# Another order of loads, score units, evacuations and casts in a two-layer decoder trunk

**Trace summary.** The page is one execution under the profiler, slowest core; times in us unless marked ns, Lnnn a source line. Parts: engine busy times, 40 slices in busy tenths (PEclk is TensorE's granted clock), DMA queues, the critical chain, the costliest instruction groups (busy, mean ns, idle before and its releaser), DMA issues.

```text
span 2685.8 us, 47635 instructions; the slowest of 8 cores (2657.9 to 2685.8 us)
## 1 busy us (share of the span) xinstructions
PE 2254.5 (84%) x14844; PEld 1136.6 (42%) x14844; DVE 1761.7 (66%) x3168; ACT 1217.2 (45%) x1872; POOL 550.5 (20%) x1045
## 2 busy tenths in 40 slices
PE   5984444666777699999999798898998989999999
PEld 3543312434444444444444343443443434444444
DVE  2768898878766543556656676676775773665557
ACT  2656787878777624311112543343443456111210
POOL 1542343322333300000000122222222220000000
PEclk9986555878889899999999899999999999999999
DMA  7312301333335392121242034647356464112203
GB/s 144 121 57 63 81 15 32 64 63 63 64 64 89 55 205 42 32 33 32 32 63 55 26 116 135 142 126 181 108 134 144 126 143 70 32 32 33 47 1 130
DMA packets 114898, 214.64 MB, mean 80 GB/s; under 512 B 8832, under 2 KB 47232, under 8 KB 114656
## 3 DMA queue, kind: packets, MB, share of 16 engines
q0 software_dynamic: 57536, 98.36, 21.9%
q1 hardware_dynamic: 57120, 113.23, 13.1%
HBM read 252.37 MB, written 49.17 MB: 112 GB/s over the span
## 4 chain that ended last, share of the span: by engine, by line
PE 67%; issue 10%; DVE 8%; ACT 6%; DMA 5%; POOL 3%; DVEq 0%; ACTq 0%; POOLq 0%; SPq 0%
PE psall L1439 17%; PE psall L1465 16%; PE psall L1797 8%; PE psall L1901 4%; PE psall L1776 3%; DMA Wg<-w_ret_in 3%; PE psall L1332 2%; PE psall L385 2%; PE psall L758 2%; PE psall L735 2%; ACT junk L961 2%; PE psall L736 1%; ACT pT L922 1%; DMA stb<-st_in 1%; DVE stb L2126 1%
## 5 line engine op out<-in xcount | busy, mean ns | idle before, releaser
L1465 PE MATMUL psall<-W,U 128*128 128x512 bf16 (+1 forms) x2176 | 462.5, 379 | 0.0
L1439 PE MATMUL psall<-HQ,W 128*128 128x512 bf16 (+1 forms) x2560 | 461.9, 343 | 0.2 <-ACT R L1502 0.2
L1558 DVE SCALAR_TENSOR_TENSOR x<-psall,nrs,x 128x512 f32<-128x512 f32 (+1 forms) x544 | 404.2, 750 | 55.4 <-DVE x L1558 4.2
L1502 ACT ACTIVATE R<-psall 128x512 bf16<-128x512 f32 (+1 forms) x320 | 160.8, 521 | 612.5 <-PE psall L1439 611.3
L1537 DVE TENSOR_TENSOR U<-R 128x512 bf16<-128x512 bf16 (+1 forms) x320 | 116.2, 377 | 334.9 <-ACT R L1502 334.8
L1439 PEld LDWEIGHTS psall<-HQ,W 128*128 128x128 bf16 x2560 | 216.4, 98 | 248.5 <-issue 8.5
L1465 PEld LDWEIGHTS psall<-W,U 128*128 128x128 bf16 (+1 forms) x2176 | 204.6, 99 | 245.3 <-issue 7.2
L1134 DVE TENSOR_SCALAR_CACHE_REDUCE junk<-acc,b_mid 128x640 bf16<-128x640 f32 (+6 forms) x168 | 237.3, 1413 | 32.4 <-POOL b_mid L1006 11.7
L961 ACT ACTIVATE junk<-acc,b_mid 128x768 bf16<-128x768 f32 (+6 forms) x168 | 228.7, 1362 | 37.9 <-POOL b_mid L1016 22.1
L758 PE MATMUL psall<-Vall,pT 128*128 128x129 bf16 x1088 | 96.3, 236 | 84.1 <-ACT pT L922 60.9
L922 ACT ACTIVATE pT<-psall 128x1024 bf16<-128x1024 f32 (+1 forms) x144 | 139.0, 970 | 42.6 <-PE psall L736 28.5
(11 more groups left out here) (292 smaller groups left out, 3629.6 us busy)
## 6 DMA issues: line engine op xcount, KB each, us to landing
stb<-st_in SPq DMA_DIRECT2D x64, 512.0 KB, 4.9
r_s<-stb SPq DMA_DIRECT2D x64, 512.0 KB, 3.1
W<-w_mlp_in POOLq DMA_DIRECT2D x16, 1024.0 KB, 15.0
W<-w_mlp_out POOLq DMA_DIRECT2D x16, 1024.0 KB, 10.9
xs<-x_p SPq DMA_DIRECT2D x16, 512.0 KB, 4.9
x<-x_p SPq DMA_DIRECT2D x16, 512.0 KB, 9.4
RT<-rot SPq DMA_DIRECT2D x16, 512.0 KB, 6.7
y_p<-x SPq DMA_DIRECT2D x16, 512.0 KB, 2.6
```

The source lines that it names most:

```text
L1439: last = pe.matmul(k.ps[u % 4][:, 0:n], lhsT=k.W1[w1_slot(l, fg)][:, kc, ffc * 128:(ffc + 1) * 128], rhs=k.HQ[:, kc, t0:t0 + n], start=(kc ...
L1465: return pe.matmul(k.ps[4 + (fg * 34 + c * 2 + half) % 4][out_part(c, half), :], lhsT=k.U[fg % 2][:, j, cols(c)], rhs=k.W2[fg % 3][:, j, h ...
L1558: v.scalar_tensor_tensor(out=half_of(k, c, half), in0=k.ps[4 + u % 4][out_part(c, half), :], scalar=k.nrs[0:n, c:c + 1], in1=half_of(k, c, ...
```

**Old kernel.**

| | before |
|---|---|
| time, median of 3 runs | 2686.08 us (2682.55 to 2995.41) |
| the profiled execution: its time, its span | 2686.86 us, 2685.8 us |
| spans of the eight cores | 2657.9 to 2685.8 us |
| granted clock of the eight cores, mean | 0.916 to 0.924 |
| TensorE busy | 2254.5 us, 84% |
| VectorE busy | 1761.7 us, 66% |
| ScalarE busy | 1217.2 us, 45% |
| GpSimd busy | 550.5 us, 20% |

**Task.**

```python
for i in range(2):                         # x is (2048 prompt + 64 sample rows, 1024) on a core
    h = rms_norm(x, ln_mix[i])
    if i == 0:                             # sparse attention
        q, k, v, qi, ki, wi = split(h @ w_in)          # q, k are normed per head
        score = einsum('th,ths->ts', wi, relu(einsum('thd,sd->ths', qi, ki)))
        sel = top_k(where(causal, score, -inf), 256)   # one set of keys for each row
        m = softmax(q @ k[sel] * 128**-0.5 + rel_bias[t5_bucket(dist)]) @ v[sel] @ w_out
    else:                                  # retention, chunks of 128 rows, 4 heads
        att = (q @ k.T) * decay_mask
        o = att @ v + (q * q_decay) @ S;  S = chunk_decay * S + (k * k_decay).T @ v
        m = (rms(o) * silu(g)) @ w_out
    x = x + m
    x = x + square(relu(rms_norm(x, ln_mlp[i]) @ w1)) @ w2
```

**Change tried.** Five places get another order: the first loads; the scores ahead of the first search step; the range of the next pair at the end of a search; the banks of the transposes at the head of the second MLP; and the sample output, its sum and the sample casts in retention. In each search step VectorE does the sample index sum, then the score sums, and only then reads the turned keys (`k_evac`) and the sample values (`s_norm`).

```diff
 def proj_sp(k):
+    sp.dma_start(out=k.rb32[:], ...).then_inc(*E.bias_in[0].up(0))
+    sp.dma_start(out=k.r31[:], ...).then_inc(*E.bias_in[1].up(0))
     load(0)
     gain_load(k, 0)
     sp.dma_start(out=k.cst[:], in_=k.d_cst).then_inc(*E.cst_in.up(0))
-    sp.dma_start(out=k.rb32[:], ...).then_inc(*E.bias_in.up(0))
-    sp.dma_start(out=k.r31[:], ...).then_inc(*E.bias_in.up(1))
-    sp.dma_start(out=k.qkg[:], ...).then_inc(*E.bias_in.up(2))
+    sp.dma_start(out=k.qkg[:], ...).then_inc(*E.bias_in[2].up(0))
...
     for c in range(1, 4):
+        sp.wait_ge(*E.win_in[c](0))
         load(c)
 def proj_pool(k):
+    g.dma_start(out=k.oneh[:], in_=k.d_oneh).then_inc(*E.oneh_in.up(0))
     g.dma_start(out=k.Win[:, 0:2, :], ...).then_inc(*E.win_in[0].up(0))
-    g.dma_start(out=k.oneh[:], in_=k.d_oneh).then_inc(*E.oneh_in.up(0))
 def bias_dve(k):
-    v.wait_ge(*E.bias_in.last())
+    v.wait_ge(*E.bias_in[0](0))
+    v.wait_ge(*E.bias_in[1](0))
...
-    v.tensor_scalar(out=k.gqs[:], ...).then_inc(*E.p_gq.up(0))
     v.wait_ge(*E.cst_in(0))
     v.tensor_copy(out=k.identb[:], in_=k.identf).then_inc(*E.ident.up(0))
+    v.wait_ge(*E.bias_in[2](0))
+    v.tensor_scalar(out=k.gqs[:], ...).then_inc(*E.p_gq.up(0))
 def attn_pe(k):
-    for u in score_units(0):
-        score(u)
-    pe.wait_ge(*E.wix_in(0)); pe.wait_ge(*E.s_hts(0))
-    for kc in range(8):
-        last = pe.matmul(k.ps[1][0:NS, 0:324], lhsT=k.hTS[:, kc, :], rhs=k.Wix[:, kc, :], ...)
-    last.then_inc(*E.s_zi.up(0))
-    for u in score_units(1):
-        score(u)
+    for i, u in enumerate(score_units(0) + score_units(1)):
+        score(u)
+        if i == 2:
+            pe.wait_ge(*E.wix_in(0)); pe.wait_ge(*E.s_hts(0))
+        if 2 <= i < 10:
+            # the matmul kc = i - 2 of the eight above; s_zi after the last
...
-    pe.wait_ge(*E.s_qs.last())
     for n, it in SLOTS:
         gs = gslot(n, it)
+        if gs == 1:
+            pe.wait_ge(*E.s_qs.last())
 def attn_act(k):                      # count
-                act.wait_ge(*E.c_mid[0](n - 1, NBIS - 1))
+                act.wait_ge(*E.c_cnt[0](n - 1, NBIS - 1))
 def attn_pool(k):
-        if it == NBIS - 1 and n + 1 < NPH:
-            for b in PAIRS[n + 1]:
-                range_small(b)
+        if it in (21, 22) and n + 1 < NPH:
+            range_small(PAIRS[n + 1][it - 21])
 def attn_dve(k):
-    for u in score_units(0):
-        accumulate(u)
-    query_split()
-    for u in score_units(1):
+    for u in score_units(0) + score_units(1):
         accumulate(u)
     for b in PAIRS[1]:
         range_lo(b)
         range_mx(b)
-    query_evac()
     masks(0)
+    query_split()
     for n, it in SLOTS:
         count(n, it)
+        if gs == 0:
+            query_evac()
...
+        for u in x_begin(gs):
+            if u[0] == "i2":
+                index_sum(u[1])
+        for u in part(score_units(n + 1), it - 1, SCORE_SLOTS):
+            accumulate(u)
         for u in x_end(gs - 1):
             k_evac(u[1])
         for u in x_begin(gs):
-            index_sum(u[1]) if u[0] == "i2" else s_norm(u[1])
-        for u in part(score_units(n + 1), it - 1, SCORE_SLOTS):
-            accumulate(u)
+            if u[0] == "k3":
+                s_norm(u[1])
         flag(n, it)
-        if it >= 20 and n + 1 < NPH:
-            (range_lo if it % 2 == 0 else range_mx)(PAIRS[n + 1][(it - 20) // 2])
+        if it in (20, 21) and n + 1 < NPH:
+            range_lo(PAIRS[n + 1][it - 20])
+            range_mx(PAIRS[n + 1][it - 20])
 def mlp_pe(k, l):                     # gain_turn; mlp_act likewise takes bank 4 + c % 4
-        if c >= 10:
-            pe.wait_ge(*E.n_ev[3](c - 2))
+        if c >= 12:
+            pe.wait_ge(*E.n_ev[3](c - 4))
+        elif c >= 10:
+            pe.wait_ge(*E.r_res(3, 15, c - 10))
...
-        norm_pe(k, 3, c, 4 + c % 2)
+        norm_pe(k, 3, c, 4 + c % 4)
 def ret_pe(k):
+            if cc == 3:
+                sample_out(h, ti)
             sample_state(h, s)
...
-            if cc == 3:
-                sample_out(h, ti)
 def ret_act(k):
-        sample_cast(h, 0)
         vg_evac(h, 0)
         for s in range(16):
             square(h, s)
             state_cast(h, s)
+            sample_cast(h, s)
...
             if s < 15:
                 vg_evac(h, s + 1)
-                sample_cast(h, s + 1)
             og_evac(h, s)
 def ret_dve(k):
-            sample_state(h, s)
             if cc == 3:
                 sample_add(h, ti)
+            sample_state(h, s)
```

More of the change, by code:

```diff
@@ L208, in load @@
         sp.dma_start(out=k.xs[c % 4][0:rows(c), :], in_=src).then_inc(*E.x_in[c % 4].up(c))
+    sp.dma_start(out=k.rb32[:], in_=k.d_relb.rearrange("o (k h) -> (o k) h", h=8)).then_inc(*E.bias_in[0].up(0))
+    sp.dma_start(out=k.r31[:], in_=k.d_relb[:, 248:256].partition_broadcast(32)).then_inc(*E.bias_in[1].up(0))
     load(0)
@@ L212, in proj_sp @@
     sp.dma_start(out=k.cst[:], in_=k.d_cst).then_inc(*E.cst_in.up(0))
-    sp.dma_start(out=k.rb32[:], in_=k.d_relb.rearrange("o (k h) -> (o k) h", h=8)).then_inc(*E.bias_in.up(0))
-    sp.dma_start(out=k.r31[:], in_=k.d_relb[:, 248:256].partition_broadcast(32)).then_inc(*E.bias_in.up(1))
-    sp.dma_start(out=k.qkg[:], in_=k.d_qkg.partition_broadcast(128)).then_inc(*E.bias_in.up(2))
+    sp.dma_start(out=k.qkg[:], in_=k.d_qkg.partition_broadcast(128)).then_inc(*E.bias_in[2].up(0))
     sp.dma_start(out=k.PT[:], in_=k.d_ptab.partition_broadcast(128)).then_inc(*E.s_pt.up(0))
     for c in range(1, 4):
+        sp.wait_ge(*E.win_in[c](0))
         load(c)
@@ L308, in bias_dve @@
     v.tensor_tensor(out=k.rbl[:], in0=k.rbd[:], in1=k.rbh[:], op=ALU.subtract).then_inc(*E.bias_w.up(2))
-    v.tensor_scalar(out=k.gqs[:], in0=k.qkg[:, 0:128], scalar1=128.0 ** -0.5, scalar2=None, op0=ALU.mult).then_inc(*E.p_gq.up(0))
     v.wait_ge(*E.cst_in(0))
     v.tensor_copy(out=k.identb[:], in_=k.identf).then_inc(*E.ident.up(0))
+    v.wait_ge(*E.bias_in[2](0))
+    v.tensor_scalar(out=k.gqs[:], in0=k.qkg[:, 0:128], scalar1=128.0 ** -0.5, scalar2=None, op0=ALU.mult).then_inc(*E.p_gq.up(0))
     ch = k.dve_chain
@@ L858, in attn_pe @@
     last.then_inc(*E.s_ht.up(0))
-    for u in score_units(0):
+    for i, u in enumerate(score_units(0) + score_units(1)):
         score(u)
-    pe.wait_ge(*E.wix_in(0))
-    pe.wait_ge(*E.s_hts(0))
-    for kc in range(8):
-        last = pe.matmul(k.ps[1][0:NS, 0:324], lhsT=k.hTS[:, kc, :], rhs=k.Wix[:, kc, :], start=(kc == 0), stop=(kc == 7))
-    last.then_inc(*E.s_zi.up(0))
-    for u in score_units(1):
-        score(u)
+        if i == 2:
+            pe.wait_ge(*E.wix_in(0))
+            pe.wait_ge(*E.s_hts(0))
+        if 2 <= i < 10:
+            kc = i - 2
+            last = pe.matmul(k.ps[1][0:NS, 0:324], lhsT=k.hTS[:, kc, :], rhs=k.Wix[:, kc, :], start=(kc == 0), stop=(kc == 7))
+            if kc == 7:
+                last.then_inc(*E.s_zi.up(0))
     pe.wait_ge(*E.s_wr(0))
@@ L1504, in mlp_act @@
             for c in turn_groups(ti):
-                norm_evac(k, 3, c, 4 + c % 2)
+                norm_evac(k, 3, c, 4 + c % 4)
         if fg == 1 and u - 20 < NT:
@@ L2380, in projection_events @@
     E.gn_in = dma_event(nc, "gn_in", range(4))
-    E.bias_in = dma_event(nc, "bias_in", range(3))
+    E.bias_in = dma_slots(nc, "bias_in", [[0]] * 3)
     E.oneh_in = dma_event(nc, "oneh_in", [0])
```

**Estimate beforehand.** Matrix work was taken to fill most of the span, with engine waits mainly in attention. Terms summed to 39 us; after allowing for the slowest core and TensorE clock, 33 us came off, predicting 2653 us, range 2625 to 2685.

**After the run.** Run time went down by 0.53%.

The changed kernel took 2670.43 us (median of 6 runs, 2668.85 to 2674.03), the kernel before 2684.47 us. The ratio is 0.9947, 95% interval 0.9932 to 0.9962: 14.2 us less (0.0053 of 2684.47), where 33 us were forecast.

What follows compares the result with a forecast made beforehand.

Steps and rivals of the forecast that it cites:

- The bound: Whole kernel: MLPs and nearly all retention are matrix work left alone; the change acts where engines wait, mainly in attention.
- Sums ahead of keys and values: Search: sums done first fill VectorE's waits of 34.4 and 29.1 us; about a quarter reaches the end, 15 us.
- The opposite risk: Attention: 26 reads of keys and values behind two sums add up to 40 us; with late x rows, 2695 us.
- The range of the next pair: Search boundaries: the range is ready, where two counts waited 10.9 and 10.6 us; half of one comes back, 5 us.
- The loads: Start: the bias begins perhaps 10 us sooner, but first x rows queue behind weights, so only 4 us saved.
- the late rows of x: Start: x rows queue behind pieces of the weights; in the slower outcome this costs another 10 us.
- The query product between score units: Ahead of the search: VectorE's 7.43 us standstill for the query product is nearly hidden, 6 us saved.
- The sample sum in retention: Retention: TensorE no longer waits 10.0 us for the sample sum before a chunk's output; 8 us saved.
- a small loss: Retention: a little of the sample sum's gain is lost to casts that wait longer, leaving 8 us.
- The new banks of the last transposes: Head of the second MLP: new banks for the last transposes give 1 us.

**Why the prediction was wrong.**

The forecast was 33 us sooner, from a sum of 39; measured were 14.2 us. The main cause of the gain is one cast in retention; the main cause of the shortfall is the search, which was to give 20 us (15 for the order of VectorE's sums, 5 for the early range) and gave 1.7.

**The bound.** It was said that MLPs and retention are matrix work that the change leaves alone, and that attention is where engines wait on each other. The output projection and the first MLP indeed kept their time to 0.1 us, and so did the second MLP from its first down-projection on. Yet retention gave most: 10.6 of the 12.5 us by which the median core ended sooner in the profiled pair, about 6 us by the middle of three executions each. The search, where most waits are, gave the least for its waits.

**Sums ahead of keys and values: the step that failed.** The prediction priced VectorE's waits for TensorE, 34.4 and 29.1 us, at a quarter and expected 15 us. With this order alone in the kernel before, the search steps concerned took 475.5 us instead of 477.3, and the total ratio was 1.0000 (0.9989 to 1.0011). VectorE's five waits for keys, values, attention output and relu summed to 85.6 us before and to 84.2 us with it. Filling a wait was taken to be worth a quarter of it, without a look at what made TensorE late. In the stretch of pairs three to seven TensorE itself waited 119.3 us for ScalarE and only 26.4 us for VectorE, and with the sums first it still waited 115.0 us for ScalarE. So VectorE doing its sums in the meantime hardly makes TensorE less late; VectorE arrives sooner at its next meeting, and waits there. That ScalarE sets the pace is read from these waits; no run changed ScalarE's work. The opposite risk, that later reads of keys and values would cost 40 us, didn't come either.

**The range of the next pair: mis-sized.** 5 us were expected of six boundaries. Alone it saved 4.3 us in the search of the first two pairs and cost 1.6 us in the other five (ratio 0.9991, 0.9981 to 1.0001). In the later pairs the counts begin up to 4.4 us sooner, but the early minima and maxima lengthen step 20 by 0.4 to 1.9 us, and the third step after the boundary waits for TensorE by up to 2.5 us more. It is the same failure: an earlier VectorE doesn't move a later TensorE.

**The loads: the risk was named, the sign was wrong.** 4 us were expected from a bias that begins 10 us sooner, with a warning about the late rows of x. The bias began 12.6 us sooner, and the projection ended 3.8 us later. The first projection matmul came at 44.7 us instead of 41.3. Three loads of x waited for pieces of the weights. The first product needs row block 0 and the emptied banks of the bias, but in program order VectorE scales row block 1 before it empties the banks of the bias, and ScalarE squares row blocks 1 and 2 before it copies the turned block 0. On all eight cores the emptied bias banks, behind row block 1, were what TensorE waited for last (12.7 us on core 2). With only these three waits for weights taken out, the first projection matmul came at 40.3 us and the projection ended 5.2 us sooner than in the changed kernel. The term was to be -4 and was +3.8, a miss of 7.8 us; as the projection's end lies between 177.0 and 180.6 us in five executions with the old loads and at 182.3 and 184.8 us in two with x held back, the sign is clear and the size is not. The Trainium skill, "Trainium Kernel Development and Optimization", Key Constraints, says that transfers from the SP, ACT and POOL queues run on the same 16 DMA engines and interleave. By that rule an early x must take from the weights. The traces agree: the last piece of weights was in at 46.0 us in the kernel before, at 41.2 us with x held back, and at 46.7 us in the new order of loads with x not held (the issue at 4.4 us plus the longest time to landing, median of the cores). Holding x back bought 5.5 us of weights and paid with 4.7 us of row block 1, whose squares began at 37.7 us instead of 33.0.

**The query product between score units: right in kind, half the size.** 6 us were expected of the 7.43 us for which VectorE stood still. The stretch from the end of the projection to the first count fell by 4.3 us, and the copy of the query that moved behind the first count lengthened that step by 1.5 us, so 2.8 us remain.

**The sample sum in retention: the size was near by luck, the cause was another.** 8 us were expected of TensorE's 10.0 us of waiting for the sample sum; retention and the head of the MLP behind it gave 10.6 in the profiled pair. But with the sum and its output moved alone, the wait fell to 2.8 us and the kernel got slower, ratio 1.0012 (1.0001 to 1.0023). With the sample cast moved alone, the wait stayed at 8.9 us and the kernel was faster, ratio 0.9973 (0.9961 to 0.9984). The prediction had counted that cast as a small loss. Before the change it stood on ScalarE ahead of the copy of the chunk's turned output, and when its state was late from HBM (up to 7.0 us of waiting), the output projection and all that follows were late too. This is shown by that run: TensorE's waits for the copy fell from 11.6 to 1.0 us. By itself it is worth 7.3 us (4.3 to 10.5 by its interval), half of the 14.2.

The sample product and its sum ahead of the state cost more than they gave, in the changed kernel too. Through the chunks of the four heads it took 557.2 us, against 559.0 with the cast moved alone and 570.0 before, so they gave 1.8 us beyond the cast. But from the last state update to the first matmul of the second MLP it took 16.6 us, against 11.4 with the cast alone and 11.3 before, so they cost 5.2 us there. On every core TensorE stood 3.1 to 3.2 us for the last sample cast, where it stood 0.2 us before. After that wait the granted clock fell: over this stretch its mean was 0.67 to 0.83 on all eight cores, against 1.00 on five cores and 0.74 to 0.92 on three before. On core 2 it was 0.50 (1.2 GHz) from 2190 to 2195 us, and eight matmuls of the output projection took 3.49 us; in the kernel before (core 4) it was 1.00 (2.4 GHz) there, and they took 1.89 us.

**The new banks of the last transposes: not measured alone.** 1 us was expected. From the first matmul of the second MLP to its first down-projection it took 65.1 us before and 62.9 us in the changed kernel, and 66.7 and 65.8 us with the cast alone and the sum alone, both with the old banks. So these banks gave about 2 us or more, as far as traces can say.

**What stays open.** The parts measured alone are the cast -7.3 us, the sample sum's place +3.2, the early range -2.4 (its interval includes no change) and sums first 0; from the traces come the projection +3.8, the head of the search -2.8 and the new banks -2.2. They add up to -7.7 us, not -14.2. Four of these terms are ratios whose intervals are 5 to 6 us wide, and the others come from one execution each, so the gap of 6.5 us can be noise, and it isn't explained further. The changed kernel with the sample product and its sum put back wasn't run. By the 1.8 and 5.2 us above it would be some 3 us faster than the changed kernel (an estimate).

The Trainium skill, "Perfetto Trace Analysis", Optimization Strategies, advises to work on the engines that hold up the matmul engine. The search here is the case in point: in pairs three to seven it was ScalarE that held TensorE up, for 119.3 us against VectorE's 26.4, and filling VectorE's waits for TensorE gave 1.8 us.

**What to carry to other kernels.**

An engine's wait for TensorE is worth nothing by itself: before pricing it, look what TensorE waits for at that time, and whether the same wait can just reappear at the next meeting. In an engine's program look instead for an instruction that waits for a transfer and stands ahead of work that others need. Here moving one such cast gave half of the measured gain, and holding a load back made the emptying of the bias banks such a case. An instruction moved back must still be ahead of its own reader: the same cast, moved back, held up the sample product that was moved forward. A load that is delayed to leave bandwidth for another pays only if nothing in program order needs it first.

**What the runs showed of the hardware.**

The load of a 512 KB sample state took 4.9 us at the median, but 11.83 us at the end of head 0 in the kernel before, with the same size as its neighbours. The time from chunk 14 to 15 of head 0, in which the cast waits for it, was 10.9 to 16.8 us over the eight cores of one execution; with the cast moved it was 8.5 us on all of them. The load had not become faster: in the changed kernel (core 2) the longest from 1600 to 1700 us still took 13.6 us from issue to landing (13.3 before, core 4), and no cast waited for it. A late load thus showed as spread between the cores, while the stretch from the second MLP's first down-projection to the end was the same on all cores to 0.1 us.

In the last chunk of retention TensorE stood 3.1 to 3.2 us for a cast on every core of the changed kernel. The mean granted clock from that chunk's state update to the next MLP's first matmul was 0.67 to 0.83, where it had been 1.00 on five of eight cores, and the stretch took 16.6 us instead of 11.3, so it grew by more than the wait. With the cast in its old place and the sample product early TensorE stood 3.1 us at the same point for VectorE; the clock was 0.67 to 0.85 and the stretch took 15.7 us.
